# Cache attention: query-key products over 256 columns, one group for four pages

### Which function is being tuned?

```python
phys = take_rows(page_table, ps // PAGE_SIZE)
k_sel = jnp.where(in_past, cache_k[phys, slot].astype(k_new.dtype), take_rows(k_new, ns))
...
logits = jnp.einsum('bqhd,bqkhd->bhqk', q, k_sel).astype(jnp.float32) * (HEAD_DIM ** -0.5)
```

### Which lines change?

kTs gets room for two pages of each of the two sequences (`[P, 2, H, 2, P]` in place of `[P, 2, H, P]`). The 16 products are issued once at the end of a step of four pages, each over 256 columns (the two pages of its sequence side by side), in place of 16 products over 128 columns after every second page. The copies write to strided places of the larger tile. The on-chip buffers are laid out in another order (PLACING) to make room.

```diff
-    ("kst", [P, 4, CC], F32, ST_V, ST_CZ), ("kTs", [P, 2, H, P], F32, ST_KOUT, ST_CZ),
+    ("kst", [P, 4, CC], F32, ST_V, ST_CZ), ("kTs", [P, 2, H, 2, P], F32, ST_KOUT, ST_CZ),
...
-                        act.activation(kTs[:, j % 2, 0:4, :], TB[0][:].rearrange("p (h n) -> p h n", h=4), ACT.Copy).then_inc(kc_A, 1)
+                        act.activation(kTs[:, j % 2, 0:4, j // 2, :], TB[0][:].rearrange("p (h n) -> p h n", h=4), ACT.Copy).then_inc(kc_A, 1)
...
-                        dve.tensor_copy(kTs[:, j % 2, 4:8, :], TB[1][:].rearrange("p (h n) -> p h n", h=4)).then_inc(kc_D, 1)
+                        dve.tensor_copy(kTs[:, j % 2, 4:8, j // 2, :], TB[1][:].rearrange("p (h n) -> p h n", h=4)).then_inc(kc_D, 1)
...
                         pe.wait_ge(kc_A, n + 2)
                         pe.wait_ge(kc_D, n + 2)
-                        if n % 2 == 0:
-                            continue
-                        if g and t % 4 == 0:
-                            pe.wait_ge(lg_done, 2 * g - 1 + t // 4)
-                        for k in range(4):
-                            for r in range(4):
-                                h = 4 * (r % 2) + k
-                                ins = mm(SB[t // 4][32 * r:32 * r + 32, P * (t % 4):P * (t % 4) + P], qsz[:, h, 2 * g + r // 2, :], kTs[:, r // 2, h, :],
-                                         k == 0, k == 3)
-                        if t % 4 == 3:
-                            ins.then_inc(kq_done, 1)
+                    if g and s % 2 == 0:
+                        pe.wait_ge(lg_done, 2 * g - 1 + s // 2)
+                    for k in range(4):
+                        for r in range(4):
+                            h = 4 * (r % 2) + k
+                            ins = mm(SB[s // 2][32 * r:32 * r + 32, 2 * P * (s % 2):2 * P * (s % 2) + 2 * P], qsz[:, h, 2 * g + r // 2, :],
+                                     kTs[:, r // 2, h].rearrange("p t n -> p (t n)"), k == 0, k == 3)
+                    if s % 2:
+                        ins.then_inc(kq_done, 1)
```

More of the change, by code:

```diff
@@ L220 @@
 ]
-PLACING = ("oT bNw iwtok Ss cmp Ws sqa SGA osb vs QK csq e8 gsb PTn utok uss Wp qm rln bT7 ub rf pairM IW cms ikTa rt hT "
-           "ut ML esel xs L ikst Tb OH vtok xTs crt ikb SGB m8p qsz ktok v2 oh relb relx m8s vst kst ya vT kTs iktok Lp CH "
-           "wrow sel iqT yp iwT cblk xtok ikT gt ytok ustok sct sq2 iqs sgt rp sq at rl Sp prow pT CL ").split()
+PLACING = ("ktok ML gsb ikb iwtok rln bT7 ikT rt xtok cms yp oh rp bNw L Wp Ws vst cblk kTs relx prow sq2 PTn ikst gt "
+           "iktok osb relb csq sq sqa iqT SGB ytok ya qsz CL wrow SGA kst Ss IW ub qm ikTa iwT v2 at rf hT Tb xTs utok "
+           "pairM iqs sel ut ustok vtok rl xs vT sct OH sgt Sp m8p crt Lp QK oT pT esel cmp e8 m8s vs CH uss ").split()
 def layer(nc, I, O):
@@ L1725, in cz @@
                     for j in range(4):
-                        n, t = g * 16 + (4 * s + j), (4 * s + j) // 2
+                        n = g * 16 + (4 * s + j)
                         pe.wait_ge(k_ld[j], g * 64 + 16 * (s + 1))
```

### What did one profiled run look like?

One profiled execution on the slowest core, in us unless ns is written; L12 is line 12 of the kernel. 1 busy time (PEld: TensorE's weight loads), 2 busy tenths in 40 slices (PEclk: granted clock), 3 DMA queues, 4 the chain that ended last, 5 costly groups with the idle time before them and its releaser, 6 DMA issues.

```text
span 2085.9 us, 40295 instructions
## 1 busy us (share of the span) xinstructions
PE 2031.4 (97%) x14517; PEld 1935.0 (93%) x14517; DVE 1244.2 (60%) x2293; ACT 888.5 (43%) x1640; POOL 165.6 (8%) x293
## 2 busy tenths in 40 slices
PE   6999999899999999999999999999999999999997
PEld 5957989899997778999999999999999999999997
DVE  5327997566667998955655555544455554455553
ACT  6424444343334333356444545533344433344443
POOL 6300000111113220010000000000000000000012
PEclk9999999999999999999999999999999999999999
DMA  9363454477768994556555555555555555555573
GB/s 240 94 127 106 128 134 130 135 227 236 237 203 291 333 323 129 147 152 197 149 154 142 157 144 147 155 142 156 146 151 150 145 157 141 156 147 152 150 204 109
DMA packets 545493, 350.54 MB, mean 168 GB/s; under 512 B 15122, under 2 KB 524346, under 8 KB 545007
## 3 DMA queue, kind: packets, MB, share of 16 engines
q1 hardware_dynamic: 518480, 263.55, 46.9%
q0 software_dynamic: 25824, 84.55, 12.5%
q10 hardware_dynamic: 1088, 1.05, 0.2%
HBM read 338.91 MB, written 10.83 MB: 168 GB/s over the span
## 4 chain that ended last, share of the span: by engine, by line
PE 68%; DVE 0%; ACT 0%; DMA 0%; issue 0%; POOL 0%; POOLq 0%; DVEq 0%; ACTq 0%
PE psG L1416 21%; PE psG L1417 21%; PE psG L1418 21%; PE psS L1413 2%; PE psM L1417 1%; PE psM L1418 1%; PE psM L1416 1%; PE psT L1410 0%; DMA vst<-in_cache_v 0%; PE psM L1410 0%; DVE OL L1285 0%; PE psM L1413 0%; PE psM L1774 0%; ACT WH L558 0%; POOL out L528 0%
## 5 line engine op out<-in xcount | busy, mean ns | idle before, releaser
L949 DVE TENSOR_TENSOR WL<-RAW,WH 128x512 fp32r<-128x512 f32 (+1 forms) x996 | 674.1, 691 | 624.4 <-ACT WH L558 622.5
L558 ACT ACTIVATE WH<-RAW 128x512 fp32r<-128x512 f32 (+1 forms) x996 | 613.8, 628 | 820.9 <-PE psG L1418 761.4
L1416 PE MATMUL psG<-XH,WH 128*128 128x320 f32 (+1 forms) x2688 | 852.8, 317 | 2.5 <-DVE WL L949 2.1
L1417 PE MATMUL psG<-XL,WH 128*128 128x320 f32 (+1 forms) x2688 | 838.5, 312 | 0.0
L1418 PE MATMUL psG<-XH,WL 128*128 128x320 f32 (+1 forms) x2688 | 836.9, 311 | 0.0
L1416 PEld LDWEIGHTS psG<-XH,WH 128*128 128x128 f32 x2688 | 507.4, 189 | 32.9 <-issue 25.0
L1417 PEld LDWEIGHTS psG<-XL,WH 128*128 128x128 f32 x2688 | 507.6, 189 | 1.6 <-issue 0.2
L1418 PEld LDWEIGHTS psG<-XH,WL 128*128 128x128 f32 x2688 | 507.5, 189 | 0.0
L1416 PE MATMUL psG<-MH,WH 128*128 128x320 f32 x960 | 297.9, 310 | 0.3 <-DVE ML L1385 0.3
L1418 PE MATMUL psG<-MH,WL 128*128 128x320 f32 x960 | 296.6, 309 | 0.0
L1417 PE MATMUL psG<-ML,WH 128*128 128x320 f32 x960 | 296.6, 309 | 0.0
(11 more groups left out here) (342 smaller groups left out, 1661.3 us busy)
## 6 DMA issues: line engine op xcount, KB each, us to landing
RAW<-in_w_in SPq DMA_DIRECT2D x160, 512.0 KB, 5.2
RAW<-in_w_ffn_down SPq DMA_DIRECT2D x96, 512.0 KB, 5.1
RAW<-in_w_ffn_gate SPq DMA_DIRECT2D x88, 512.0 KB, 4.8
RAW<-in_w_ffn_up SPq DMA_DIRECT2D x88, 512.0 KB, 4.7
kst<-in_cache_k POOLq DMA_DIRECT2D x64, 512.0 KB, 4.2
vst<-in_cache_v POOLq DMA_DIRECT2D x64, 512.0 KB, 6.0
RAW<-in_w_out SPq DMA_DIRECT2D x32, 512.0 KB, 4.7
RAW<-in_w_attn_br SPq DMA_DIRECT2D x16, 512.0 KB, 5.0
```

The lines of the kernel that those rows point to most:

```text
L558: act.activation(WH[:, s % 2, 4 * r:4 * r + 4, c], RAW[:, s, 4 * r:4 * r + 4, c], ACT.Copy).then_inc(hi_done, 1)
L949: dve.tensor_tensor(WL[:, s, k, c], RAW[:, s, k, c], WH[:, s % 2, k, c].bitcast(F32), ALU.subtract).then_inc(lo_done, 1)
L1416: pe.matmul(out, WH[:, s % 2, k], hi, start=start, stop=False)
L1417: pe.matmul(out, WH[:, s % 2, k], lo, start=False, stop=False)
```

### What were the times without the change?

| what | value |
|---|---|
| time, median of 3 runs | 2095.02 us (2094.37 to 2096.9) |
| span of the profiled execution | 2085.9 us |
| busy PE (matmul) | 2031.4 us, 97% |
| busy PEld (weight load) | 1935.0 us, 93% |
| busy DVE (VectorE) | 1244.2 us, 60% |
| busy ACT (ScalarE) | 888.5 us, 43% |
| chain of waits that ended last | PE 68% of the span |
| ScalarE copies to kTs (L759) | 64, mean 597 ns |
| VectorE copies to kTs (L1169) | 64, mean 686 ns |

### What was predicted before the run?

TensorE was taken to bound the cz stage; 16 groups fewer at 0.25 us (4.0 us) plus 0.8 us at the transposes behind groups made 4.8 us saved, forecast 2090.4 us, range 2088.2 to 2093.2 us.

### What happened to the run time?

Run time stayed within half a per cent, down by 0.48%.

| | before | after |
|---|---|---|
| time, median of 11 runs each | 2089.24 us (2088.11 to 2099.43) | 2083.40 us (2079.80 to 2090.05) |
| ratio after / before | | 0.9952, 95% interval 0.9938 to 0.9966 |
| span of the profiled execution | 2085.9 us | 2088.5 us |
| start of the run to the first copy to kTs | 410.9 us | 418.9 us |
| first copy to kTs to the first `sel` (the cz stage) | 216.0 us | 210.6 us |

The change made the kernel faster by 0.48%, 10.1 us of 2095, with an interval of 7.1 to 13.0 us. Where the medians and the ratio disagree, the ratio is what compares runs made beside each other; the 11 runs of before lie in two groups, six at 2088.1 to 2089.2 us and five at 2094.4 to 2099.4 us, and the median jumps between them with the mix.

The account below looks back on a forecast made before the run.

Parts of the forecast that it names:

- The forecast's own sum: In the cz stage: 4.0 us from 16 groups fewer plus 0.8 us from the transposes behind them, 4.8 us in all.
- TensorE bounds the stage: In the cz stage TensorE is busy for all 55.00 us of a window, so its saving should come off the end.
- columns cost the same in wide and narrow products: Products in the cz stage: 0.83 ns a column, 0.85 us per old group and about 1.70 us per new one.
- the weight loads add nothing: In the cz stage half the weight loads go, but they are hidden under the streaming and add nothing.
- a fixed cost of 16 of the 32 groups is saved: In the cz stage each group has 0.25 us beside its columns; 16 times 0.25 us goes, 4.0 us.
- filling and draining: The 0.25 us of each 1.10 us group of products in the cz stage that is not streaming of columns.
- the longer wait of VectorE in its program order: Slower case, cz stage: VectorE waits 0.85 us longer, TensorE eight times about 0.9 us, 7 us; 2097.3 us; chance of slower 0.04.
- nothing outside the stage would change: Whole kernel: only the cz stage's 4.8 us is taken off the time; no term for any stretch outside it.

### Why was the prediction wrong?

The forecast was 2090.4 us, range 2088.2 to 2093.2 us; measured were 2083.4 us and a ratio of 0.9952. The direction was right, the size was not: 4.6 us forecast, 10.1 us measured (7.1 to 13.0). (The forecast's own sum, 4.8 us, gives 2090.2 us; the 0.2 us change nothing.)

- **That TensorE bounds the stage, so that its saving comes off the end: right.** The stage of the cached keys went from 216.0 to 210.6 us, TensorE was busy for all of a 55 us window inside it both before and after, and from the stage's end to the kernel's end both profiled executions took 1459.0 us.
- **That columns cost the same in wide and narrow products, that the weight loads add nothing, and that a fixed cost of 16 of the 32 groups is saved: right.** A group of 256-column products costs 1.96 us in place of twice 1.10 us. With one group per four pages but 128-column products, twice as many and with twice the weight loads, it lasted 1.88 us against 1.87 us, and the stage was 209.9 us. That this fixed cost is filling and draining, as the prediction called it, was not shown; the switch between full-array products and strips of 32 also comes once per group, and no run separates the two.
- **That this sums to 4.8 us: close, 5.4 us were measured.** The term left out, 0.6 us, is the end of the stage, where TensorE waits for VectorE's last logits: 1.84 us before, 1.25 us after, because VectorE's other work now runs under the longer last group.
- **That the longer wait of VectorE in its program order would not reach TensorE: right.** The profile shows no wait of TensorE for VectorE between the first group and the last.
- **That nothing outside the stage would change: this is the step that failed.** The prediction let only the stage's saving reach the end. It had no term for the new buffer places, nor for TensorE's granted clock in the first 200 us, where some stretches run at half (1.2 GHz in place of 2.4). It put both at nothing without a reason. Kernels with the old products and new places, whose stage was no shorter at full clock, ran at 0.9983 (0.9971 to 0.9995; with the larger kTs) and 0.9986 (0.9975 to 0.9996; places only), 3 to 4 us less, while the unaltered kernel before ran at 1.0002. The change with its buffers mostly at their old places ran at 0.9973 (0.9958 to 0.9987), just the 5.4 us of the stage; with the new places it ran at 0.9950 and 0.9952. These differences are each just clear of noise, and between the last two kinds the intervals overlap.
- **The starting point, 2095.02 us from three runs, was one of two levels.** The kernel before takes either 2087 to 2089 or 2093 to 2102 us, and the share of the longer runs went from 5 of 11 in one comparison to 22 of 23 in another. A forecast in absolute time inherits that choice, some 7 us, which is more than the change in the stage.

The main cause of the measured outcome: of 10.1 us, 5.4 us are the 16 groups of products fewer, shown by the stage's length in every trace with them (209.9 to 210.6 us against 215.9 and 216.0 us; 214.6 us in the kernel with new places only, where the half clock at the stage's start was missing; from the fifth copy to kTs to the stage's end, with all at full clock, 196.2 to 196.5 us against 201.1 to 201.2 us). The other 4.7 us go with the new places, by the differences between kernels with and without them (2.9 and 3.6 us with the old products, 4.6 us with the new ones). How they come about stays open. The early clock seems to have a part in it: ahead of the stage the traces differ only where one execution has half clock (17 to 41 us of it in the first 400 us), and on the same chip the kernels with new places have fewer runs of 2093 us and more (3 of 12 against 24 of 28, 7 of 12 against 31 of 34). But the profiled executions of these kernels were themselves ones with much half clock, 37 to 41 us, so none shows the gain from within. And the listed mean clocks do not carry all of it: the kernels with new places and old products took 2087.2 to 2090.7 us at a mean clock of 0.988 or 0.989, where the kernel before took 2093.9 and 2094.8 us. Why places should matter was not found. Nor was it settled whether it is these places or many others as well: only one new order was tried with the old products. The changed kernel that kept 80 places also had fewer runs on the upper level than before, 8 of 12 (2087.6 us and more, as its stage is 5.4 us shorter) against 24 of 28.

### What carries over to other kernels?

Where small groups of products sit between the matmuls of a TensorE-bound stage, count the groups: each cost 0.25 to 0.3 us here beside its columns, with 32 records of 128 or of 256 columns or 64 of 128. Measure such a change by the length of its stage between two landmarks in the traces, which repeated within 0.1 us at like clock, and not by the span, which moved by 8 us with the early clock in these traces. And when a diff also moves buffers, run the move alone: here it was worth 3 to 4 us beside the 5.4 us of the change itself.

### What did the runs show of the hardware?

- Four strips of 32 partitions run side by side: 32 records over 256 columns, each 0.21 us of streaming at the measured 0.83 ns a column, take 1.93 us together, where one after another they would take 6.8 us. The Trainium skill ("TensorEngine Tiling (Array Packing)", section "Key Properties") says that different tiles of the array can load weights and multiply at the same time; the traces agree: with twice the weight loads over the same columns a group took 1.88 us against 1.87 us.
- Half clock can strike busy work: the twelve weight products at 160 us took 1.81 us in one execution and 3.24 us in another. In the executions profiled, 17 to 41 us at half lay in the first 400 us, and the stage began between 410.9 and 421.2 us.
- The whole time of the kernel before fell into two levels some 7 us apart on the same chip (4 runs at 2087.4 to 2089.0 us, 24 at 2093.2 to 2101.7 us). The lower level went with a mean granted clock of 0.990 or 0.991, the upper with 0.984 to 0.988. How often each occurred changed from one comparison to the next (5 of 11 long, 24 of 28, 22 of 23), and beside the same kernel on the same chip with the places of the buffers.
